# A modulation's sums moved from TensorE to VectorE, two stream orders changed, and the second MLP product in plain fp32

## The edit

The units of f = 1 are no longer summed on TensorE during the z loop. VectorE weighs them during the early items, into the part of the score array that heads 2 and 3 fill later; `weighed_sums(1)` follows K of the last head, and the columns are made after the last K. Their 8 units are spread through the early stream, and unit K 1 1 comes ahead of them there. Two of the four SV units are used inside the z loop (k = 5), the other two behind it. The f = 3 sums of the z loop move from k = 6 to k = 4. Seven taps of the convolution at k = 6 are made later. M2 multiplies whole fp32 weights by whole fp32 hidden values, straight from the ring, and all splitting for it is gone.

```diff
-        items += m(1) + [("K", h, 0), ("SC", h - 1), ("Q", h), ("K", h, 1)]
-
-    items += [("RG", 0), ("RG", 1), ("MS",)] + [("RG", i) for i in range(2, NBANK)] + [("SC", H - 1), ("MC",), ("SK",)]
+        items += m(1) + [("K", h, 0)] + ([("WS",)] if h == H - 1 else []) + [("SC", h - 1), ("Q", h), ("K", h, 1)]
+
+    items += [("WC",), ("RG", 0), ("RG", 1), ("MS",)] + [("RG", i) for i in range(2, NBANK)] + [("SC", H - 1), ("MC",), ("SK",)]
...
-WEIGHED_AT = {("MB", 2, k): k for k in range(KB)}
-LATE_SUMS = {1: [("MB", 1, k) for k in range(4)], 3: [("MB", 1, k) for k in range(4, KB)],
-             6: [("MB", MF - 1, k) for k in range(KB // 2)]}
+MOD_SEQ = {1: 0, 0: 1, 2: 2, 3: 3}
+WEIGHED_AT = {("MB", f, k): KB * x + k for x, f in enumerate((1, 2)) for k in range(KB)}
+
+WEIGHED = {("Q", 0): [0], ("SC", 0): [1], ("K", 1, 1): [2], ("K", 2, 0): [3, 4, 5], ("SC", 1): [6], ("K", 2, 1): [7]}
+LATE_SUMS = {4: [("MB", MF - 1, k) for k in range(KB // 2)]}
+
+
+STATE_VALUES = {5: [0, 1], KB - 1: [2, 3]}
...
+        units += [("MB", 1, k) for k in WEIGHED.get(it, ()) if it[0] != "K"]
         if it[0] == "K01":
             units += [("K", 0, 0)] + PAIRS[0] + [("K", 0, 1)] + [u for pair in PAIRS[1:] for u in pair] + [("K", 1, 0)]
         elif it[0] == "Q":
             units += [("Q", it[1], 0), ("Q", it[1], 1)]
+            if it[1] == 1:
+                units.append(("K", 1, 1))
...
+        units += [("MB", 1, k) for k in WEIGHED.get(it, ()) if it[0] == "K"]
...
-        units += [("MB", 2, k)] + late[2 * k:2 * k + 2]
-    units += [("SV", e) for e in range(4)]
+        units += [("MB", 2, k)] + LATE_SUMS.get(k, [])
+        units += [("SV", e) for e in STATE_VALUES.get(k, ())]
...
-SPLIT = [u for u in UNITS if u[0] == "K"] + M2_UNITS
+SPLIT = [u for u in UNITS if u[0] == "K"]
...
-        hidp = at("hidp", [MLP // P, 2, OWN], X + 2 * D * 4, F32R)
-        M2_OFF = X + 2 * D * 4 + MLP // P * 2 * OWN * 4
-        m2hi = [at(f"m2hi{n}", [KB, P], M2_OFF + 2 * n * D * 4, F32R) for n in range(2)]
-        m2lo = [at(f"m2lo{n}", [KB, P], M2_OFF + (2 * n + 1) * D * 4, F32R) for n in range(2)]
-        assert M2_OFF + 4 * D * 4 <= ra.off - 2 * DV * 4
+        hidf = at("hidf", [MLP // P, OWN], X + 2 * D * 4)
...
+        turned_at = lambda f: ps[:, mod_bank(f) if f else 7, 16 * (f == 1):16 * (f == 1) + 16]
+        weighed_into = lambda f, w: p32[:, :, H - 2 + w, :] if f == 1 else macc[:, w, :, :]
...
-                def weigh(k):
-
-                    u = ("MB", 2, k)
+                def weigh(f, k):
+
+                    u = ("MB", f, k)
                     loaded(dve, u)
+                    if (f, k) == (1, 0):
+                        dve.wait_ge(pe_split, DONE["K", 0, 1])
                     for w in (0, 1):
-                        c = cond[:, w, k:k + 1]
+                        c, into = cond[:, w, k:k + 1], weighed_into(f, w)
                         if k == 0:
-                            mm = dve.tensor_scalar(macc[:, w, :, :], slot(u)[:, :, :], c, None, ALU.mult)
+                            mm = dve.tensor_scalar(into, slot(u)[:, :, :], c, None, ALU.mult)
                         else:
-                            dve.wait_ge(macc_ok, 2 * k - 1 + w)
-                            mm = dve.scalar_tensor_tensor(macc[:, w, :, :], slot(u)[:, :, :], c, macc[:, w, :, :],
-                                                          ALU.mult, ALU.add)
+                            dve.wait_ge(macc_ok, 2 * WEIGHED_AT[u] - 1 + w)
+                            mm = dve.scalar_tensor_tensor(into, slot(u)[:, :, :], c, into, ALU.mult, ALU.add)
                         mm.then_inc(macc_ok, 1)
...
+                    if it[0] != "SC":
+                        for k in WEIGHED.get(it, ()):
+                            weigh(1, k)
...
+                            for k in WEIGHED.get(it, ()):
+                                weigh(1, k)
                             decay_mask(it[1] + 1)
                             rotate_k0(it[1] + 1)
...
+                    elif it[0] == "WS":
+                        mod_rows(1)
+                    elif it[0] == "WC":
+                        mod_part(1)
...
+                        weigh(2, k)
+                        conv_taps(7 if k < KB - 2 else 0)
 
                 for d in (0, 1):
                     for h in range(H):
                         dve.wait_ge(eq_ok, H * d + h + 1)
                         dve.tensor_tensor(qs[:, d, 2 * h:2 * h + 2, :], q[:, 2 * h:2 * h + 2, OC:], each(eq[:, d, h, :], 2),
                                           ALU.mult).then_inc(qs_ok, 1)
-                weigh(KB - 1)
-                conv_taps(63)
+                weigh(2, KB - 1)
+                conv_taps(70)
                 mod_rows(2)
...
-                    dve.tensor_tensor(h_, h_, h_, ALU.mult).then_inc(hid_ok, 1)
+                    dve.tensor_tensor(hidf[:, 2 * i:2 * i + 2, :], h_, h_, ALU.mult).then_inc(hid_ok, 1)
...
-                    dve.wait_ge(pe_split, DONE["M2", n, 3])
-                    gated(ps[:, bank("M2", n), 0:OWN], n, M_G2, x1).then_inc(x1_half, 1)
-                    dve.wait_ge(x1_half, n + 1)
-                    gated(ps[:, bank("M2", n), OWN:2 * OWN], n, M_G2, x1).then_inc(gf["dve"], 1)
+                    dve.wait_ge(pe_units, full("M2", n))
+                    gated(ps[:, bank("M2", n), 0:OWN], n, M_G2, x1).then_inc(gf["dve"], 1)
...
+                def weighed_sums(f):
+
+                    pe.wait_ge(cols_ok, 2)
+                    for w in (0, 1):
+                        pe.wait_ge(macc_ok, 2 * KB * f - 1 + w)
+                        for j in range(CT):
+                            rows_j = slice(j * (P // CT), (j + 1) * (P // CT))
+                            mm = pe.matmul(two(ps[rows_j, mod_bank(f), 0:2 * P]), first_cols[:, w, :],
+                                           weighed_into(f, w)[:, 2 * j:2 * j + 2, :], start=(w == 0), stop=(w == 1))
+                    mm.then_inc(macc_sums, 1)
...
+                        if h == H - 1:
+                            pe.wait_ge(mrow_ok, 1)
...
+                    elif it[0] == "WS":
+                        pe.wait_ge(q_cp, H - 1)
+                        weighed_sums(1)
+                    elif it[0] == "WC":
+                        pe.wait_ge(q_cp, H)
+                        mod_columns(1)
...
-                    if k == 5:
-                        mod_columns(1)
                     for u in LATE_SUMS.get(k, ()):
                         mod_sums(*u[1:])
-
-                context_units("SV", 4, 7)
+                    context_units("SV", STATE_VALUES.get(k, ()), 7)
 
...
-                def split_unit(n, part, out):
-
-                    u = ("M2", n, part)
-                    hi, lo = parts(u)
-                    pe.wait_ge(w_lo, SPLIT_AT[u] + 1)
-                    for k in range(KB):
-                        first, last = part == 0 and k == 0, part == 3 and k == KB - 1
-                        b = KB * part + k
-                        pe.wait_ge(hid_lo, b // 2 + 1)
-                        if last:
-                            pe.matmul(out[:, 0:OWN], lo[:, k, :], hidp[:, b, 0, :], start=False, stop=False)
-                        mm = pe.matmul(out[:, 0:2 * OWN], hi[:, k, :], flat(hidp[:, b, :, :]), start=first, stop=last)
-                        if not last:
-                            mm = pe.matmul(out[:, 0:OWN], lo[:, k, :], hidp[:, b, 0, :], start=False, stop=False)
-                    mm.then_inc(pe_split, 1)
+                def hid_block(b):
+                    pe.wait_ge(hid_ok, b // 2 + 1)
+                    return hidf[:, b, :]
 
                 for n in range(KB):
                     out = own_bank("M2", n)
                     for part in range(4):
-                        split_unit(n, part, out)
+                        unit(("M2", n, part), out[:, 0:OWN], lambda k: hid_block(KB * part + k),
+                             first=(part == 0), last=(part == 3)).then_inc(pe_units, 1)
```

More of the change, by code:

```diff
@@ L114, in stream_units @@
         units += [("U", j), ("U", j + KB)]
-    late = [u for k in sorted(LATE_SUMS) for u in LATE_SUMS[k]]
     for k in range(KB):
-        units += [("MB", 2, k)] + late[2 * k:2 * k + 2]
-    units += [("SV", e) for e in range(4)]
+        units += [("MB", 2, k)] + LATE_SUMS.get(k, [])
+        units += [("SV", e) for e in STATE_VALUES.get(k, ())]
     for h in range(H):
@@ L139 @@
 SUMMED_AT = {u: n for n, u in enumerate(SUMMED)}
-NM2 = 4
-M2_UNITS = [u for u in UNITS if u[0] == "M2"]
-SPLIT = [u for u in UNITS if u[0] == "K"] + M2_UNITS
+SPLIT = [u for u in UNITS if u[0] == "K"]
 SPLIT_AT = {u: s for s, u in enumerate(SPLIT)}
@@ L154, in buffers @@
             b = ("K0", u[2])
-        elif u[0] == "M2":
-            b = ("M2", M2_UNITS.index(u) % NM2)
         else:
@@ L167 @@
 AHEAD["SC", 0] = AHEAD.pop(("K", 1, 0))
-WHOLE = [u for u in UNITS if u[0] not in ("MA", "K", "MB", "M2", "S0")]
+WHOLE = [u for u in UNITS if u[0] not in ("MA", "K", "MB", "S0")]
```

(85 more changed lines are left out.)

## The computation

```python
sh1, sc1, g1, sh2, sc2, g2 = split(silu(cond) @ w_mod + b_mod)  # context and latent tokens each have a cond
h = rmsnorm(x) * (1 + sc1) + sh1
u, q, k, v, rg, bg = split(h @ w_in)          # w_in is 1024 x 12288
a = silu(rmsnorm(dwconv(glu(u)))) @ w_conv_out
b = (silu(rg) * head_norm(retention(q, k, v, s0))) @ w_ret_out   # also gives the new state
x = x + g1 * ((sigmoid(ga) * a + sigmoid(gb) * b) @ w_out)
x = x + g2 * (square(relu((rmsnorm(x) * (1 + sc2) + sh2) @ w_mlp1)) @ w_mlp2)
y = rmsnorm(x)
```

## The kernel as it stood

| What | Value |
|---|---|
| Median of 3 runs | 602.87 us (601.74 to 679.54) |
| Profiled execution, its own time | 602.07 us |
| Its span, slowest core | 599.9 us (cores 595.0 to 599.9) |
| TensorE busy | 576.4 us, 96% |
| VectorE busy | 361.3 us, 60% |
| ScalarE busy | 165.2 us, 28% |
| DMA | 140.20 MB, mean 234 GB/s |
| Chain that ended last | TensorE 92%, DMA 4%, VectorE 2% |
| A weight unit of 512 KB, issue to landing | 5.8 us (median) |
| Granted TensorE clock | 0.99 |

### One profiled run, no edit

The page is one execution under the profiler, slowest core; times in us unless marked ns, Lnnn a source line. Parts: engine busy times, 40 slices in busy tenths (PEclk is TensorE's granted clock), DMA queues, the critical chain, the costliest instruction groups (busy, mean ns, idle before and its releaser), DMA issues.

```text
span 599.9 us, 10340 instructions; the slowest of 8 cores (595.0 to 599.9 us)
## 1 busy us (share of the span) xinstructions
PE 576.4 (96%) x4338; PEld 547.9 (91%) x4338; DVE 361.3 (60%) x744; ACT 165.2 (28%) x268; POOL 64.2 (11%) x45
## 2 busy tenths in 40 slices
PE   4799999999999999999999999999999999999996
PEld 3577999999999999977798899999999999999996
DVE  4576887557365959987999589600114312276774
ACT  4565513131203430000020123810001111165651
POOL 0000221212104600000001416100000000000000
PEclk8799999999999999999999999999999999999999
DMA  8999945132149998837469969988888988889831
GB/s 249 317 324 337 319 149 195 71 107 70 42 132 283 292 338 291 233 110 227 126 211 271 313 225 312 294 268 269 269 274 252 310 259 270 271 275 328 299 128 39
DMA packets 37918, 140.20 MB, mean 234 GB/s; under 512 B 4208, under 2 KB 4336, under 8 KB 37616
## 3 DMA queue, kind: packets, MB, share of 16 engines
q1 hardware_dynamic: 37872, 139.54, 72.6%
HBM read 138.41 MB, written 1.11 MB: 233 GB/s over the span
## 4 chain that ended last, share of the span: by engine, by line
PE 92%; DMA 4%; DVE 2%; issue 1%; SPq 0%; ACT 0%; DVEq 0%
PE ps L1310 44%; PE ps L1302 13%; PE ps L1554 8%; PE ps L1427 7%; DMA ring<-w_shared 4%; PE ps L1269 3%; PE ps L1556 3%; PE ps L1391 2%; PE ps L1351 2%; PE ps L1466 2%; PE ps L1228 2%; PE ps L1207 1%; PE ps L1284 1%; PE ps L1215 1%; DVE macc L743 0%
## 5 line engine op out<-in xcount | busy, mean ns | idle before, releaser
L1310 PE MATMUL ps<-hown,ring 128*128 128x144 f32 (+1 forms) x896 | 118.1, 293 | 0.0
L1310 PEld LDWEIGHTS ps<-hown,ring 128*128 128x128 f32 x896 | 116.8, 190 | 0.4 <-ACT q L598 0.4
L1005 DVE SCALAR_TENSOR_TENSOR conv<-glu,vec,conv 128x192 f32<-128x192 f32 x240 | 81.6, 415 | 0.0
L1310 PEld LDWEIGHTS ps<-h,ring 128*128 128x128 f32 x512 | 63.0, 190 | 0.7 <-issue 0.5
L1310 PE MATMUL ps<-h,ring 128*128 128x144 f32 x512 | 63.4, 286 | 0.0
L1554 PE MATMUL ps<-hidp,m2hi 128*128 128x288 f32 x256 | 62.8, 339 | 0.0
L1556 PE MATMUL ps<-hidp,m2lo 128*128 128x144 f32 x248 | 57.0, 230 | 0.0
L1554 PEld LDWEIGHTS ps<-hidp,m2hi 128*128 128x128 f32 x256 | 47.7, 189 | 0.0
L731 DVE TENSOR_TENSOR m2lo<-ring,m2hi 128x1024 fp32r<-128x1024 f32 x32 | 38.1, 1222 | 15.7 <-ACT m2hi L533 15.7
L1556 PEld LDWEIGHTS ps<-hidp,m2lo 128*128 128x128 f32 x248 | 47.4, 191 | 0.0
L1310 PE MATMUL ps<-z,ring 128*128 128x144 f32 x256 | 34.2, 287 | 2.9 <-DMA ring<-w_shared 2.9
(11 more groups left out here) (222 smaller groups left out, 904.1 us busy)
## 6 DMA issues: line engine op xcount, KB each, us to landing
ring<-w_shared SPq DMA_DIRECT2D x232, 512.0 KB, 5.8
xT<-x_t SPq DMA_DIRECT2D x8, 576.0 KB, 17.4
xraw<-x_rows SPq DMA_DIRECT2D x8, 512.0 KB, 9.6
ring<-w_mine SPq DMA_DIRECT2D x6, 512.0 KB, 5.5
dist<-dist_t SPq DMA_DIRECT2D x1, 2080.0 KB, 24.1
rope<-rope_t SPq DMA_DIRECT2D x1, 1024.0 KB, 18.5
xo<-x_own SPq DMA_DIRECT2D x1, 576.0 KB, 8.5
y_t<-outb SPq DMA_DIRECT2D x2, 288.0 KB, 2.2
```

The lines of the kernel that those rows point to most:

```text
L1005: dve.scalar_tensor_tensor(grid(conv[:, k, :]), src, w, grid(conv[:, k, :]), ALU.mult, ALU.add).then_inc(cv, 1)
L1310: mm = pe.matmul(out, slot(u)[:, k, :], rhs(k), start=(first and k == 0), stop=(last and k == KB - 1))
```

## Forecast, written ahead of the run

The prediction took TensorE to bound the kernel and summed 602.9 - 2.7 (sums out, fold in) - 2.5 (waits for weights) + 0.3 = 598.0 us, with a range of 594.0 to 602.5 us.

## Measured

The kernel needs nearly the same time, 0.29% less.

The change makes the kernel 0.3% faster: 600.45 us (median of 18 runs, 598.59 to 651.14) against 601.9 us for the kernel before (18 runs). The ratio is 0.9971, with a 95% interval of 0.9961 to 0.9982. Some executions are slower by some per cent, with the cores of one die or of both at a lower granted clock, and every ratio here leaves these out. The forecast was 4.9 us less; 1.75 us (0.0029 x 602) were gained. The profiled execution took 601.48 us, with a span of 599.7 us on its slowest core, core 5.

The account below looks back on a forecast made before the run.

Parts of the forecast that it names:

- TensorE bounds the kernel: Whole kernel: TensorE is busy for 96% of the span and makes 92% of the chain.
- only waits of TensorE that open or close move the end: Whole kernel: besides TensorE work that goes, only TensorE waits that appear or disappear change the end time.
- Net 2.7 us less: z loop: f = 1 sums of twice 1.86 us (3.7 us) leave TensorE, a fold of about 1.00 us comes in.
- at most 0.5 us: Early items: TensorE's wait for VectorE's weighing, 2.5 us a unit, which fits into VectorE's idle gaps.
- M2 neither gains nor loses: M2: plain fp32 costs TensorE the same as two interleaved fp32r passes, 62.8 us, judged by M1's 63.4 us.
- I count 2.5 us of the 2.9 as saved: Values stage: TensorE's 2.9 us standstill for weights shrinks by 2.5 us, as more weights are already in the ring.
- The way to the other side: Early key units: late weighing holds a ring slot, delaying a key unit twice by 5.8 us, giving 609.6 us.

## Review

### Why the prediction was wrong: the values stage got a new wait

The main cause: the time that the change took off TensorE brought it 5.0 us sooner to head 0's values and so to their mean, for which GpSimd adds the values up, and GpSimd's add was held off by VectorE's convolution taps and ended no sooner than before. An add that takes 0.80 us when free took 13.98 us in the kernel after, and TensorE stood idle until it was done, for 1.3 to 2.9 us by core (2.31 on the profiled one). With only the order of VectorE's taps changed, so that a one-input tap falls soon after each of GpSimd's two adds, the add took 4.10 us, the stretch from the first values to the mean fell from 25.0 to 22.2 us, and the kernel took 597.28 us against 601.39 for the kernel before (ratio 0.9938, where the change alone gives 0.9971).

Point by point:

- "TensorE bounds the kernel": right, in that it is busy for 96% of the span before and after and every change in time was found in its stretches. But from "only waits of TensorE that open or close move the end" the forecast went on to waits for VectorE and for weights alone, and put a wait for GpSimd at nothing without a reason.
- "Net 2.7 us less" for the sums out and the fold in: right in kind, too small in size. The stretch with the z loop shrank by 5.0 us, not 3.7: besides two groups of sums of 1.86 us, the columns of that modulation (0.58 us) left it, and so did the changes between kinds of matmul (a z product with a group of sums behind it took 7.77 us and the product after it 5.90, one without sums 5.80). The early stretch grew by 1.6 us, not 1.0. Net 3.4 us.
- TensorE waits for the weighing on VectorE "at most 0.5 us": right. Three units took 7.25 us where VectorE had a gap of 7.52, the key unit behind them began on TensorE without a wait, and TensorE's timeline shows no idle time in the whole early stretch of the profiled core.
- M2 neither gains nor loses: right. 62.8 us became 62.9, and the stretch from the MLP's norm to the final norm is 132.0 us on either side.
- "I count 2.5 us of the 2.9 as saved" in the values stage: this is the step that failed. The wait for weights did shrink, from 2.9 to 0.4 us on the profiled cores. But it was not the only thing that could hold TensorE there. Before, the stretch from the first values to the mean took 21.9 to 25.3 us, as the waits for weights differed by core; after, it takes 25.0 us on every core, set by GpSimd. On five cores the next stretch took 1.4 to 1.7 us more besides, as TensorE's granted clock was lower behind the wait (0.58 over 2.5 us on the profiled core). The core with the longest sum paid 38.8 us for both stretches where it had been 37.4: 1.4 us lost in place of 2.5 gained. With the 3.4 us above this makes 2.0 less; the longest sum of TensorE's stretches fell by 1.7, and the ratio says 1.75. The 2.5 us were also too many by themselves: they were read on the one core that waited longest, and three cores had waited for no weights there. With the hold broken, the longest of the eight stretches fell by 2.0 us (25.3 to 23.3), the median by 1.0 (23.2 to 22.2).
- The way to the other side, a ring slot held by a late weighing that delays a key unit twice by 5.8 us: did not happen; there was no such wait in the early stretch.

What made the hold expensive now? Before, GpSimd was done 2.7 to 6.1 us ahead of TensorE's matmul for the mean, by core, and this is what the forecast could have read. The change brought TensorE 5.0 us sooner from the column sums to the values. VectorE's taps did not come sooner: the product of the z loop at k = 6 now stands behind two state-value units on TensorE, VectorE idled 3.55 us for it where it had idled 0.19, and the one-input tap that lets GpSimd in came 0.7 us later after the column sums than before. (The seven taps moved out of the loop do not shift it: the same taps stand ahead of it, and VectorE has no gap there.) Together that is 5.7 us, of which 2.7 had been to spare, so a wait of 3.0 us on a core that waits for no weights; 2.9 us were measured. The forecast looked at what VectorE costs TensorE directly and not at GpSimd.

That the kind of VectorE's tap makes the hold, two tensor inputs (SCALAR_TENSOR_TENSOR) or one (TENSOR_SCALAR), is borne out three times: the add ends 0.73 us after VectorE's first TENSOR_SCALAR tap in the kernel after and also with the taps moved apart; an add that became ready during two such taps took 0.80 us, and one that came just after them 12.27 us. That it is the second input, and no other difference of the two instructions, no run tests. The Trainium skill, page "SBUF — State Buffer", section "Who interferes with whom", states that a VectorE instruction with two SBUF inputs contends with a GpSimd instruction that reads SBUF, and that one with at most one input, outside the two-port modes, does not. The traces agree with it: 13.98 us against 0.80; in which mode the TENSOR_SCALAR taps ran, they do not show.

That TensorE's clock fell because of the wait is read from the eight cores of one profile, of which the five that were idle the longest (2.3 to 2.9 us) have the longer stretch behind it and the three others (1.3 to 1.7 us) have not, and from a run without the wait, where that stretch took 12.1 to 12.2 us on all eight. The Trainium skill, page "TensorE: Matmul & The Clock Gate", section "HAM oscillation — how this bites in real kernels", has a matmul kernel in which each wait of TensorE for DMA brings its lower clock back. Here the wait was for GpSimd, and the trace agrees: granted clock 1.00 until the wait, 0.58 behind it.

### What to carry to other kernels

When work is taken off the engine that sets the end, write down for the next joins what each other engine will be doing at the new, sooner time; a wait that disappears only uncovers the next one. Note also how much time each join has to spare on the core that has the least (2.7 us here), and read a wait on all cores before it is counted as a gain (2.9 us on one core here, none on three). An instruction's mean in the page hides such a thing: compare the longest and the shortest of the same shape (0.80 and 13.98 us here). Keep long runs of two-input VectorE work away from a GpSimd add that TensorE needs, or put one-input instructions between them.

### What the runs showed of the hardware that was not expected

- GpSimd's add was not held for one VectorE instruction but through a whole run of them: 13.98 us across some 40 SCALAR_TENSOR_TENSOR taps of 0.33 us each, back to back. It never got in between two of them.
- A one-input tap lets in one add, and the next add can be shut out again: with seven more taps behind the one-input pair, the first add got through and the second, of 0.49 us, took 3.01 us.
- The weights split into two fp32r passes (288 and 144 columns) and the plain fp32 product (144 columns) cost TensorE the same: 62.8 and 62.9 us for 256 blocks.
